# Cores own tokens symmetric about a centre: half the frequencies of the sequence sums, mirrored tiles by a negated sine matrix, two halo tokens

### What is the reference?

```python
def fourier_group(f, w_fmix):        # f: (4, 2048, 1024), 8 groups of 128 channels
    fg = f.reshape(B, S, 8, 128).astype(float32)
    spec = jnp.fft.fft2(fg, axes=(1, 3), norm='ortho').real.astype(f.dtype)
    out = jnp.einsum('bsgc,gcd->bsgd', spec, w_fmix)
    return out.reshape(B, S, 1024)

u = rmsnorm(x, norm1_g)
q, k, v, f = split(u @ w_in)          # 8 query heads, 2 key heads, of 128
a_out = rmsnorm(attention(rope(rmsnorm(q)), rope(rmsnorm(k)), v), attn_out_g)
f_out = rmsnorm(fourier_group(f, w_fmix), fourier_out_g)
h = x + concat([a_out, f_out]) @ w_out
up = depthwise_conv3(rmsnorm(h, norm2_g) @ w_up)       # needs the tokens beside each token
h = h + (silu(gate) * val) @ w_down
y = rmsnorm(h, final_g)
```

### What does the change do?

A core owns 512 tokens on each side of a centre (0 or 1024) instead of 1024 in a row. Frequencies i and -i have the same cosine sum and opposite sine sum, so the sequence sums are made for 0 to 513 only, as 257 even and 257 odd ones; tiles 0 to 3 read the mirrored frequencies with a third channel matrix (the sine matrix negated) and are written into `mixT` in reverse. The halo is two tokens: their attention has eight rows for four, their Fourier part is `halo_f`, 32 products of one column in place of `x_unit`'s 32; tile 8 goes. The two evictions at the end of a head become one reciprocal and one product over both banks. The early Fourier tiles stand at steps 100, 108, 116, 124 for 100, 107, 114, 121, each transposed four steps later for five. The convolution's zero lies in the middle, so window 0 of the up product needs a column of part 1, the remaining normalisations of part 1 precede the first up product, and the third window has 344 columns for 342.

```diff
 NOWN = T + 2
+NF = 257
+UT = T + 4
 HD = 128
 NH = 8
...
                         mm(ps(b)[:, c:c + 128], ccs[:, a, :], wfb[:, g * 128:(g + 1) * 128], True, True,
                            [("ccs", 0), ("wfb", 0)], [("ps", b)])
-                copy_any(1, AB[:, 2 * i:2 * i + 2, :, :], ps(b).rearrange("p (g a d) -> p g a d", g=2, a=2),
-                         [("ps", b)], [("AB", 2 * i), ("AB", 2 * i + 1)])
+                pv = ps(b).rearrange("p (g a d) -> p g a d", g=2, a=2)
+                ks = [("AB", 2 * i), ("AB", 2 * i + 1)]
+                copy_any(1, AB[:, 2 * i:2 * i + 2, 0:2, :], pv, [("ps", b)], ks)
+                tsc(AB[:, 2 * i:2 * i + 2, 2, :], pv[:, :, 1, :], -1.0, None, ALU.mult, None, [("ps", b)], [("ABm", i)])
             return go
 
         def fold_at(par, a, t, g):
...
-        def x_unit():
-            b = z_bank()
-            for g in range(8):
-                for t in range(4):
-                    ap, key = fold_at(0, 0, t, g)
-                    mm(ps(b)[:, g:g + 1], ap, CSF[:, 8192 + t:8193 + t], t == 0, t == 3,
-                       [key, ("CSF", 0)], [("ps", b)])
...
         def z_unit(g, par, a):
             def go():
@@ -749,19 +739,12 @@
                 rank = par == 0 and a == 0
                 for t in range(4):
                     ap, key = fold_at(par, a, t, g)
-                    mm(ps(b), ap, csf[:, 2 * par + a, t, :], t == 0, t == 3 and not rank,
+                    mm(ps(b, NF), ap, csf[:, 2 * par + a, t, :], t == 0, t == 3 and not rank,
                        [key, ("CSF", 0)], [("ps", b)])
                 if rank:
-                    mm(ps(b), f_lo[0:1, 4, g * 128:(g + 1) * 128], rkt[0:1, :], False, True,
+                    mm(ps(b, NF), f_lo[0:1, 4, g * 128:(g + 1) * 128], rkt[0:1, :], False, True,
                        [("f_lo", 4, g // 4), ("rkt", 0)], [("ps", b)])
-                copy_any(1, ZT[:, a, g, par:1024:2], ps(b), [("ps", b)], [("ZT", a, g, par)])
-                if par == 1:
-                    if a == 0:
-                        stt(ZTh[:, 0, g:g + 1], ps(b, 1), hm[:, 1:2], xh[:, g:g + 1], ALU.mult, ALU.add,
-                            [("ps", b), ("hm", 0), ("xh", 0)], [("ZTh", a, g)])
-                    else:
-                        tsc(ZTh[:, 1, g:g + 1], ps(b, 1), nm1[:, 0:1], None, ALU.mult, None,
-                            [("ps", b), ("nm1", 0)], [("ZTh", a, g)])
+                copy_any(1, ZT[:, a, g, par:2 * NF:2], ps(b, NF), [("ps", b)], [("ZT", a, g, par)])
             return go
 
         def atail(tl, col0):
@@ -783,55 +766,70 @@
             b = z_bank()
...
+        def halo_f():
+            b = z_bank()
+            pv = ps(b, 16).rearrange("p (h t) -> p h t", t=2)
+            for tok, (i, comps) in enumerate(((513, (0, 2)), (512, (0, 1)))):
+                for g in range(8):
+                    for a, cmp_ in enumerate(comps):
+                        mm(pv[:, g, tok:tok + 1], AB[:, g, cmp_, :], ZT[:, a, g, i:i + 1], a == 0, a == 1,
+                           [("AB", g), ("ABm", g // 2), ("ZT", a, g, i % 2)], [("ps", b)])
+            copy_any(1, ohT[:, 1], pv, [("ps", b)], [("ohT", 1)])
 
         hs = {}
...
-            for b in range(2):
-                pv = ps(4 + b, 258).rearrange("p (t c) -> p t c", c=129)
-                recip(rl[:, 2 * b:2 * b + 2].unsqueeze(2), pv[:, :, 128:129], [("ps", 4 + b)], rlkeys[2 * b:2 * b + 2])
-                tt(O_sb[:, 2 * b:2 * b + 2, h, :], pv[:, :, 0:128],
-                   rl[:, 2 * b:2 * b + 2].unsqueeze(2).to_broadcast([128, 2, 128]), ALU.mult,
-                   [("ps", 4 + b)] + rlkeys[2 * b:2 * b + 2], [("O_sb", b, h)])
+            pv = psum_t[:, 4 * 512:6 * 512].rearrange("p (b c) -> p b c", c=512)[:, :, 0:258].rearrange(
+                "p b (t c) -> p b t c", c=129)
+            pk = [("ps", 4), ("ps", 5)]
+            rl4 = rl.rearrange("p (b t) -> p b t", t=2).unsqueeze(3)
+            recip(rl4, pv[:, :, :, 128:129], pk, rlkeys)
+            tt(O_sb[:, :, h, :].rearrange("p (b t) c -> p b t c", t=2), pv[:, :, :, 0:128],
+               rl4.to_broadcast([128, 2, 2, 128]), ALU.mult, pk + rlkeys, [("O_sb", h)])
             stt(sqa.rearrange("p (t c) -> p t c", t=4), O_sb[:, :, h, :], 1.0 / 1024.0, O_sb[:, :, h, :], ALU.mult,
-                ALU.mult, [("O_sb", 0, h), ("O_sb", 1, h)], [("sqa", 0)])
...
         def out_mm(t):
-            rows = 128 if t < 8 else 1
+            i0, st = (128 * (t - 4), 1) if t >= 4 else (1 + 128 * (3 - t), 2)
             b0 = outb[t]
             for g in range(8):
                 for a in range(2):
-                    if t < 8:
-                        lhs, zk = ZT[:, a, g, t * 128:(t + 1) * 128], [("ZT", a, g, 0), ("ZT", a, g, 1)]
-                    else:
-                        lhs, zk = ZTh[:, a, g:g + 1], [("ZTh", a, g)]
-                    mm(ps(b0 + g // 4)[:rows, (g % 4) * 128:(g % 4 + 1) * 128], lhs, AB[:, g, a, :], a == 0, a == 1,
-                       zk + [("AB", g)], [("ps", b0 + g // 4)])
+                    mm(ps(b0 + g // 4)[:, (g % 4) * 128:(g % 4 + 1) * 128], ZT[:, a, g, i0:i0 + 128],
+                       AB[:, g, a * st, :], a == 0, a == 1,
+                       [("ZT", a, g, 0), ("ZT", a, g, 1), ("AB", g), ("ABm", g // 2)], [("ps", b0 + g // 4)])
             pk = [("ps", b0), ("ps", b0 + 1)]
             pout = psum_t[:, b0 * 512:(b0 + 2) * 512]
...
         outp = {}
-        OT = [1, 2, 3, 4, 5, 6, 7, 8, 0]
-        NEARLY = 4
+        OT = [4, 5, 6, 0, 1, 2, 3, 7]
+        ET = [100, 108, 116, 124]
+        NEARLY = len(ET)
...
-               [("mixT", 1, t)])
+            c0 = 1 + t * 128
+            md = mixT[:, 8:16, c0:c0 + 128] if t >= 4 else mixT[:, 8:16, c0 + 127:c0 - 1:-1]
+            tt(md, pb.rearrange("p (h t) -> p h t", t=128), gfT[:, :].unsqueeze(2).to_broadcast([128, 8, 128]), ALU.mult,
+               [("ps", b), ("gfT", 0)], [("mixT", 1, t)])
...
-            if (p < 2 or p % 8 in (1, 2, 4, 6)) and fill:
+            if (p < 2 or p % 8 in ((1, 2, 4, 6) if p < 72 else (1, 2, 5))) and fill:
                 fill.popleft()()
...
                 wx = A.alloc("wx", R_A, 16384, BF16)
                 dma("pool", wx, wout_d[:, 8192:16384], [], [("wx", 0)], "c_wx", max_dma_last_dim=8192)
-            if p >= 100 and (p - 100) % 7 == 0 and (p - 100) // 7 < NEARLY:
-                out_mm(OT[(p - 100) // 7])
-                out_norm(OT[(p - 100) // 7])
-            if p >= 105 and (p - 105) % 7 == 0 and (p - 105) // 7 < NEARLY:
-                out_tr(OT[(p - 105) // 7])
+            if p in ET:
+                out_mm(OT[ET.index(p)])
+                out_norm(OT[ET.index(p)])
+            if p - 4 in ET:
+                out_tr(OT[ET.index(p - 4)])
             if p == 128:
...
-                    todo[-1] = lambda: (u2_part(0, 15), u2_edges())
+                if wi == 1:
+                    todo[-1] = lambda: (u2_part(1, 15), u2_edges())
...
+        def u2_rest(sums):
+            while stq and sums:
                 stat_mm(*stq.pop(0))
             for fn_ in todo:
                 fn_()
+            del todo[:]
 
         S_.phase = "P6"
...
-        dve(lambda e: e.memset(psum_t[:, 5 * 512 + 342:5 * 512 + 344], 0.0), [], [("ps", 5)])
+        wcols = [(0, 344), (342, 344), (684, 344)]
+        wkeys = [(0, 1), (1, "e"), (1, 2)]
...
             for pi in range(2):
                 cglob = blk * 2 + pi
                 if cglob == 0:
+                    u2_rest(False)
                     for wi in range(3):
                         for gv in range(2):
                             up_mms(2 * pi + gv, 3 * gv, wi)
                             if wi == 0 and gv == 0:
-                                u2_rest()
+                                u2_rest(True)
                 for gv in range(2):
...
 def _token_order(half):
-    off = half * T
+    base = half * T
     j = np.arange(512)
-    mirror = np.where(j == 0, 512, 1024 - j)
-    oth = np.concatenate([1024 + j, np.where(j == 0, 1536, 2048 - j)])
-    halo = 1024 if half == 0 else 2047
-    tok = lambda i: (np.asarray(i) + off) % S
-    return tok(np.arange(T)), tok(np.concatenate([j, mirror])), tok(oth), int(tok(halo))
+    own = np.arange(-512, 512)
+    mir = np.concatenate([j, np.where(j == 0, -512, -j)])
+    oth = np.concatenate([1024 + j, np.where(j == 0, 512, 1024 - j)])
+    halo = np.array([-513, 512])
+    tok = lambda i: (i + base) % S
+    return tok(own), tok(mir), tok(oth), tok(halo)
 
 def _const_tables(half):
...
+    tab = np.zeros((4, 512, NF))
     for par in range(2):
-        k = T * half + 2 * kk + par
-        ang = 2.0 * np.pi * ((jj[:, None] * k[None, :]) % S) / S
-        sg = 1.0 if par == 0 else odd
+        i = 2 * kk + par
+        ang = 2.0 * np.pi * ((jj[:, None] * i[None, :]) % S) / S
```

More of the change, by code:

```diff
@@ L148, in build_program @@
     rope_d = dram("rope", [S + 128, 256])
-    dft_d = dram("dft", [128, 4 * 4 * 512 + 4], BF16)
-    rk_d = dram("dftrow", [1, 512], BF16)
```

(178 more changed lines are left out.)

27 lines of the change are left out of this document (12 added, 15 removed).

### What does the profiler show before the change?

The page is one execution under the profiler, slowest core; times in us unless marked ns, Lnnn a source line. Parts: engine busy times, 40 slices in busy tenths (PEclk is TensorE's granted clock), DMA queues, the critical chain, the costliest instruction groups (busy, mean ns, idle before and its releaser), DMA issues.

```text
span 1554.3 us, 25416 instructions; the slowest of 8 cores (1542.8 to 1554.3 us)
## 1 busy us (share of the span) xinstructions
PE 1468.4 (94%) x10060; PEld 884.7 (57%) x10139; DVE 720.5 (46%) x1023; ACT 458.4 (29%) x800; POOL 70.2 (5%) x97
## 2 busy tenths in 40 slices
PE   5789899899978999999999999999999999999996
PEld 2334444555657766666664466664456666446655
DVE  2167367544545447444442234443234444223477
ACT  3256451366864222222220022220002222002244
POOL 1112010000000000000000000000000000000000
PEclk9899999999999999999999999999999999999999
DMA  9886315200503814225233553333453523355205
GB/s 217 157 185 168 77 32 117 55 1 1 137 1 137 146 34 93 55 56 109 42 67 60 105 103 61 71 66 55 82 108 61 103 42 73 55 103 109 55 13 205
DMA packets 44118, 132.79 MB, mean 85 GB/s; under 512 B 3809, under 2 KB 15074, under 8 KB 43874
## 3 DMA queue, kind: packets, MB, share of 16 engines
q0 software_dynamic: 23856, 90.44, 31.6%
q1 hardware_dynamic: 19858, 39.67, 8.1%
q10 hardware_dynamic: 288, 1.05, 0.4%
HBM read 213.21 MB, written 8.39 MB: 143 GB/s over the span
## 4 chain that ended last, share of the span: by engine, by line
PE 87%; DMA 4%; DVE 4%; issue 2%; ACT 1%; DVEq 0%; SPq 0%; ACTq 0%; POOL 0%; POOLq 0%
PE psum L212 86%; DMA arena<-xT_own 3%; DVE arena L234 2%; DVE arena L240 1%; ACT arena L228 1%; DMA arena<-xT_oth 1%; PE psum L216 1%; DMA arena<-rope 1%; DVE arena L251 0%; DVE arena L911 0%; DVE arena L238 0%; DVE arena L256 0%; SPq L259 0%; DVEq L1412 0%; DVEq L172 0%
## 5 line engine op out<-in xcount | busy, mean ns | idle before, releaser
L212 PE MATMUL psum<-arena 128*128 128x344 bf16 (+8 forms) x9818 | 1459.2, 308 | 73.5 <-ACT arena L228 19.9
L212 PEld LDWEIGHTS psum<-arena 128*128 128x128 bf16 x9897 | 869.4, 98 | 645.1 <-issue 100.4
L240 DVE SCALAR_TENSOR_TENSOR arena<-psum,arena 128x1026 f32<-128x1026 f32 (+2 forms) x216 | 250.3, 1166 | 350.7 <-ACT arena L228 330.8
L228 ACT ACTIVATE arena<-psum,arena 128x1026 f32<-128x1026 f32 (+5 forms) x128 | 131.1, 1027 | 758.6 <-PE psum L212 757.8
L234 DVE TENSOR_TENSOR arena<-psum,arena 128x512 f32<-128x512 f32 (+8 forms) x266 | 165.6, 627 | 292.0 <-PE psum L212 223.3
L228 ACT ACTIVATE arena<-arena 128x4 f32<-128x4 f32 (+16 forms) x286 | 157.2, 563 | 205.7 <-DVE arena L234 132.5
L228 ACT ACTIVATE arena<-psum 128x1024 bf16<-128x1024 f32 (+5 forms) x272 | 171.9, 666 | 121.6 <-PE psum L212 83.5
L234 DVE TENSOR_TENSOR arena<-arena 128x256 f32<-128x256 f32 (+12 forms) x265 | 170.3, 671 | 40.8 <-ACT arena L228 16.9
L244 DVE TENSOR_SCALAR arena<-arena 128x1024 bf16<-128x1024 f32 (+5 forms) x50 | 33.9, 695 | 65.5 <-DMA arena<-xT_own 38.2
L240 DVE SCALAR_TENSOR_TENSOR arena<-arena 128x512 bf16<-128x512 f32 (+6 forms) x97 | 54.9, 612 | 3.8 <-ACT arena L228 1.9
L256 DVE CAST arena<-psum 128x512 bf16<-128x512 f32 (+1 forms) x37 | 26.2, 710 | 49.3 <-PE psum L212 47.6
(11 more groups left out here) (23 smaller groups left out, 16.5 us busy)
## 6 DMA issues: line engine op xcount, KB each, us to landing
arena<-wup POOLq DMA_DIRECT2D x22, 2048.0 KB, 13.1
arena<-wdn POOLq DMA_DIRECT2D x12, 1536.0 KB, 10.2
arena<-xT_nat SPq DMA_DIRECT2D x16, 513.0 KB, 9.9
arena<-win POOLq DMA_DIRECT2D x4, 2048.0 KB, 25.4
arena<-xT_oth SPq DMA_DIRECT2D x16, 512.0 KB, 5.9
arena<-wout POOLq DMA_DIRECT2D x4, 2048.0 KB, 21.2
arena<-xT_own SPq DMA_DIRECT2D x14, 513.0 KB, 11.1
y<-arena SPq DMA_DIRECT2D x12, 384.0 KB, 3.3
```

Source lines behind the costliest of these rows:

```text
L212: return S_.op("pe", lambda e: e.matmul(out, lhsT, rhs, start=start, stop=stop, skip_group_check=skip), reads, writes)
L228: return S_.op("act", lambda e: e.activation(out, in_, func, **kw), reads, writes)
L240: return dve(lambda e: e.scalar_tensor_tensor(out, in0, scalar, in1, op0, op1), reads, writes)
```

### What were the times without the change?

| | before |
|---|---|
| median time, us | 1553.06 |
| profiled execution, us | 1555.87 (span 1554.3, cores 1542.8 to 1554.3) |
| PE busy | 1468.4 us, 94% |
| VectorE (DVE) busy | 720.5 us, 46% |
| ScalarE (ACT) busy | 458.4 us, 29% |
| PE share of the chain that ended last | 87% |
| PE busy in 310 to 390 us (attention with filling) | 77.56 of 80 us |
| PE busy in 430 to 480 us (attention with `out_mm`) | 35.67 of 50 us |

### What did the forecast say?

The prediction took PE to pace attention with its filling units, so PE work shed there shortens the kernel. Its terms, -14.4 - 1.5 - 4 + 1.2 + 2 = -16.7 us, gave 1536 us, range 1527 to 1547.

### Did it help?

The kernel now needs 0.84% less time.

| | before | after |
|---|---|---|
| median time, us | 1554.61 | 1540.94 |
| ratio after / before | | 0.9916, 95% interval 0.9894 to 0.9939 |
| profiled execution: cores, us | 1542.8 to 1554.3 | 1532.3 to 1539.1 |
| PE busy, us | 1468.4 | 1460.5 |
| DVE busy, us | 720.5 | 707.4 |

What follows compares the result with a forecast made beforehand.

Steps and rivals of the forecast that it cites:

- the mechanism: Attention with its filling units: PE sets the pace (busy 19.50 of 20 us), so what PE sheds there shortens the kernel.
- the sum of -16.7 us: Whole kernel: -14.4 - 1.5 - 4 + 1.2 + 2 us, giving 1536 us.
- The halved sums: Filled attention: 136 sequence-sum products at 257 columns for 512 lose 106 ns each, 14.4 us, nearly all counting.
- tile 8: Its 16 products take 1.1 us, with its transposes about 1.5 us, all removed.
- The price of a column: PE matmuls: 0.416 ns a column, from up products of up to 344 columns at 143 ns each.
- The moved Fourier tiles: Late attention: at steps 100, 108, 116, 124 the normalisations keep clear of the heads' ends, an estimated 4 us back.
- The costs: Added work at the up products: 1.2 us for more columns and about 2 us of waiting before the first finishes.
- Two more columns in 1408 up products: Up products: two columns added in 88 x 16 products cost 1.2 us.
- The wait for four more parts and two edges: Before the first up product finishes: four more normalised parts and two edges at 0.49 us each, about 2 us.
- The feared other side: Attention: ScalarE and buffer turnaround set the pace, the 14.4 us become PE waits, granted clock falls; about 1560 us.

### Why was the prediction right?

It gave 1536 us (1527 to 1547), and the kernel took 1540.9 us for 1554.6 before, 13.0 us less by the ratio. The direction and the mechanism were right; the sum of -16.7 us was nearly 4 us too large. The halved sums gave some 4 us less than their term and tile 8 gave nothing that shows; the merged evictions, which had no term, gave a part of this back. So the sum came as near as it did partly by luck.

**The main cause is the halved sequence sums.** The prediction said that PE paces the filled part of attention, so that 255 columns fewer in 136 products, at 0.416 ns a column, save 14.4 us. With the products put back to 512 columns in the changed kernel, it took 1552.57 us, ratio to the kernel before 0.9982: 0.0066 of the 0.0084 gained, or about 10 us, hang on these columns. PE was busy 19.50 of 20 us in this stretch before and 19.30 after, at the full clock, with ScalarE at 13.85 and 15.99: PE paces it in both.

**The size of that term was off, through a wait that grew.** The 64 filled steps from the 9th exponential to the 73rd hold eight ends of heads and 124 of the sums' 128 full products. These start 216 ns apart with 512 columns and 112 ns with 257, which makes 12.9 us. But putting the columns back lengthened the steps by 9.6 us only. The other 3.3 us are at the ends of heads. There PE must wait until VectorE has emptied two banks, and the filling that lies between covers this. From the start of the last product of the filling to that of the value product behind it takes 0.63 us with 257 columns and 0.31 with 512; as the product itself is 0.10 us shorter, PE waits 0.42 us longer, and 8 x 0.42 = 3.3 us. (The profile shows 0.35 us of idle time at each end with half the filling, and none with 512 columns.) The merged eviction isn't to blame: with it split in two again a head took 9.95 us for 9.84.

That the whole filled stretch still fell by 12.9 us is due to what else changed there: with the columns put back it took 89.2 us for 92.5 before, 3.3 us less. The merged ends of heads are in this, and so are the eight one-row products of 257 columns for 512, by the same spacing about 0.8 us (an estimate); no run separated these smaller shares.

The price of a column was sound: the two spacings give 104 ns for 255 columns, where the prediction had 106. And 192 successive output products of 342 columns start within 27.88 us, 145.2 ns each, 142.5 for the columns at 2.4 GHz and 2.7 beside them. The Trainium skill, "TensorE: Matmul & The Clock Gate", section "Wait — 56ns, not 53.3ns?", states N / 2.4 GHz and about 2.5 ns a matmul; the trace agrees, and the fixed part nearly cancels where only the number of columns changes.

**The moved Fourier tiles** were put at 4 us, because their normalisation met the ends of heads on VectorE. The stretch from the 101st to the 128th exponential fell from 48.4 to 44.4 us. With the old steps alone put back it took 49.3, the waits of over 3 us returned, and the kernel took 1544.6 us. The size came out, but waits are only a part of it: in core 3 PE idles 13.7 us of this stretch before, 11.1 after and 13.6 with the old steps, while its mean granted clock is 0.89, 0.92 and 0.86. So a part of the 4 us is matmuls that no longer run at half clock, which the prediction had no term for. The 2.18 us that each tile still costs come from order on one engine: the exponential stands behind two small activations that wait 2.45 us for VectorE. The Trainium skill, "TensorE: Matmul & The Clock Gate", section "Architectural detail: the array is 16× 32×32, not 1× 128×128", says of queues that "ACT/DVE are strict FIFO"; the trace agrees, the exponentials starting right behind those two.

**Tile 8** was to give 1.5 us. Its products and transposes are gone (1.09 and 0.35 us in the kernel before), but from the last exponential to the first wide output product it is 42.4 us before and 42.5 after. With the old steps, without tile 8, it was 41.4, so about 1 us was there to be had. Two things hide it. The eight transposes of the last early tile now stand behind the last exponential, 0.5 us: four cores take 41.9. In the other four a part of this stretch runs at half clock, and they take 43.1 to 43.7. The prediction left out that the later steps push work and slow clock into this stretch.

**The costs** were right. Two more columns in 1408 up products were put at 1.2 us and measured 1.4 (834.0 us for 832.6). The wait for four more parts and two edges was put at 2 us and measured 1.7 (15.7 us from the first up product to the first conv for 14.0); without the two columns that need them it was 14.1.

**The feared other side**, ScalarE and the turnaround pacing attention so that the gain turns into waits, is there in small: 0.42 us a head. The granted clock stayed at 1.00 in filled attention.

### What carries over to other kernels?

Work that fills an engine's gaps is worth its full time only as long as it stays longer than the wait it covers: when halving filler, subtract from the gain the waits that come to light, here about a quarter of it (3.3 of 12.9 us). Look up which steps put a long chain of one engine across another chain's turn; moving it by a few steps gave nearly 4 us here for no work saved. Where a border in the data moves, look at which part the first consumer now needs first.

### What was not expected of the hardware?

Soon after the handover the matmuls run at half clock for a while, and what PE waited for just before doesn't tell the cases apart. In the changed kernel PE waits 0.52 us and seven times 0.18 for the normalised parts, then runs 12.57 us without a stop, waits 2.19 us for VectorE's convolution, and within 1.1 us of the end of that wait the clock falls from 2.4 to 1.2 GHz, in all eight cores. The windows of core 3 (PE busy, granted clock, DMA share, GB/s):

```profile
592.00:602.00 10.00, 9.88 (x69) 1.00 0.89 144
602.00:604.50 2.50, 0.31 (x3) 1.00 0.00 0
604.60:607.90 3.30, 3.30 (x13) 0.50 0.00 0
```

And with the two columns left out, where most of the short waits are gone but the long one stands as before:

```profile
601.60:603.80 2.20, 0.00 (x0) 1.00 0.01 2
604.00:610.00 6.00, 6.00 (x43) 1.00 0.01 3
```

Here the clock falls in one core of eight. That looks like the doing of the short waits, but the kernel before speaks against it: all its cores wait five times 0.16 to 0.18 us and once 2.20, the clock falls in seven of them, and core 7 keeps the full clock. Each fall follows a wait of 2.2 us, and not each such wait brings one. What decides is open; the moment at which the wait falls is left, and no run varies that alone.

The price is clear. From the second to the fifth conv it is 25.1 us with the fall and 23.4 without, in core 7 of the kernel before as in the seven cores with the two columns left out: 1.7 us. It is no cost of the change, since the kernel before pays it in seven cores.
